# Attention tiles dealt to the steps between score rows by column count

### What is the reference?

```python
def one_block(args):
    qi, qc = args
    sc = jnp.einsum('bhqd,bhkd->bhqk', qi, k).astype(jnp.float32) * scale
    mask = key_chunk[None, :] <= qc[:, None]
    sc = jnp.where(mask, sc, -jnp.inf)
    p = jax.nn.softmax(sc, axis=-1).astype(v.dtype)
    return jnp.einsum('bhqk,bhkd->bhqd', p, v)
```

### What does the change do?

The tiles of a group keep their order. Before, a step took an equal number of them; now a tile goes to the step in which the middle of its columns falls, when the group's columns are divided equally.

```diff
+    def columns(b, j):
+        return TPB - max(0, j - TPB * b)
+
     def dealt(some, n):
-        return [some[i * len(some) // n:(i + 1) * len(some) // n] for i in range(n)]
+        whole, done, parts = sum(columns(*tile) for tile in some), 0, [[] for _ in range(n)]
+        for tile in some:
+            parts[(2 * done + columns(*tile)) * n // (2 * whole)].append(tile)
+            done += columns(*tile)
+        return parts
```

### What does the profiler show before the change?

One profiled execution on the slowest core, in us unless ns is written; L12 is line 12 of the kernel. 1 busy time (PEld: TensorE's weight loads), 2 busy tenths in 40 slices (PEclk: granted clock), 3 DMA queues, 4 the chain that ended last, 5 costly groups with the idle time before them and its releaser, 6 DMA issues. The chain is left out here.

```text
span 2768.8 us, 34309 instructions
## 1 busy us (share of the span) xinstructions
PE 2424.0 (88%) x11680; PEld 1937.1 (70%) x11680; DVE 1125.1 (41%) x2016; ACT 911.6 (33%) x1676; POOL 425.7 (15%) x248
## 2 busy tenths in 40 slices
PE   7999999999698998899766967989998984799898
PEld 5888887787466766676554856777777773577787
DVE  5000000000333334333247754667766775645543
ACT  6111110011232333232343113555555554434332
POOL 2222241230111111111015210000000000502210
PEclk9999999999789999998887986999989997999999
DMA  4222222221222222222365443221122204645642
GB/s 168 79 73 68 80 72 77 83 83 45 75 72 76 70 70 72 80 64 69 112 212 142 120 125 91 62 59 34 32 60 59 61 8 142 205 137 152 197 137 76
DMA packets 228715, 256.05 MB, mean 92 GB/s; under 512 B 60272, under 2 KB 159344, under 8 KB 223728
## 3 DMA queue, kind: packets, MB, share of 16 engines
q1 hardware_dynamic: 203888, 208.11, 26.3%
q10 hardware_dynamic: 23616, 43.00, 4.1%
q0 software_dynamic: 1152, 4.19, 0.5%
HBM read 157.21 MB, written 98.04 MB: 92 GB/s over the span
## 5 line engine op out<-in xcount | busy, mean ns | idle before, releaser
L66 PE MATMUL bankD<-hT_hi,d_w_hi 128*128 128x512 f32 x512 | 240.0, 469 | 12.5 <-POOL d_w_lo L606 12.5
L1543 ACT ACTIVATE pT<-turn 128x512 fp32r<-128x512 f32 (+1 forms) x320 | 158.8, 532 | 258.4 <-PE turn L1669 258.1
L1600 DVE TENSOR_TENSOR pT<-turn,pT 128x512 fp32r<-128x512 f32 (+1 forms) x320 | 184.2, 606 | 96.2 <-ACT pT L1543 95.1
L1584 DVE TENSOR_REDUCE chunk_max<-scores 128x1 f32<-128x512 f32 (+2 forms) x320 | 186.8, 607 | 83.0 <-PE scores L1655 56.2
L67 PE MATMUL bankD<-hT_lo,d_w_hi 128*128 128x512 f32 x512 | 213.0, 416 | 0.0
L68 PE MATMUL bankD<-hT_hi,d_w_lo 128*128 128x512 f32 x512 | 212.7, 415 | 0.0
L66 PE MATMUL bankA<-hT_hi,w_hi 128*128 128x512 f32 x544 | 212.2, 390 | 0.0
L68 PE MATMUL bankA<-hT_hi,w_lo 128*128 128x512 f32 x544 | 211.7, 389 | 0.0
L67 PE MATMUL bankA<-hT_lo,w_hi 128*128 128x512 f32 x544 | 211.6, 389 | 0.0
L66 PE MATMUL scores<-k_sb,q_sb 96*128 96x512 f32 (+2 forms) x320 | 135.0, 422 | 77.5 <-ACT probs L1533 40.2
L331 DVE TENSOR_TENSOR v_raw<-bankA,v_raw 128x512 fp32r<-128x512 f32 x16 | 11.0, 691 | 447.3 <-ACT v_raw L289 447.3
(11 more groups left out here) (224 smaller groups left out, 5036.3 us busy)
## 6 DMA issues: line engine op xcount, KB each, us to landing
projT<-stage ACTq DMA_DIRECT2D x68, 256.0 KB, 2.4
projT<-d_stage ACTq DMA_DIRECT2D x64, 256.0 KB, 2.4
e_l_in<-projT SPq DMA_DIRECT2D x64, 256.0 KB, 4.5
qT<-out_b SPq DMA_DIRECT2D x64, 192.0 KB, 2.2
q_sb<-qT SPq DMA_DIRECT2D x16, 768.0 KB, 10.3
w_raw<-in_w_in_dram SPq DMA_DIRECT2D x16, 512.0 KB, 4.4
hgTok<-v_raw SPq DMA_DIRECT2D x16, 512.0 KB, 2.6
gateTok<-stage ACTq DMA_DIRECT2D x32, 256.0 KB, 2.0
```

Source lines behind the costliest of these rows:

```text
L66: pe.matmul(out, a_hi, b_hi, start=first, stop=False)
L1543: act.activation(pT[:, at % RING, 0, r0 * P:], turn[:, TURN_AT[tile] % 3, r0 * P:], ACT.Copy)\
L1584: dve.reduce_max(chunk_max[:, c:c + 1], scores[:, s_bank(i, c), 0:width(i, c)], AX.X)\
L1600: dve.tensor_tensor(pT[:, at % RING, 1, r0 * P:], turn[:, TURN_AT[tile] % 3, r0 * P:], pT[:, at % RING, 0, r0 * P:].bitcast(F32), ALU.subt ...
```

### How fast was the old version?

| | before |
|---|---|
| time, median of 3 runs | 2764.9 us (2763.38 to 2768.29) |
| the profiled execution's own time | 2770.54 us |
| its span | 2768.8 us |
| PE busy | 2424.0 us (88%) |
| DVE busy | 1125.1 us (41%) |
| ACT busy | 911.6 us (33%) |
| attention, 1778 to 1856 us (78 us, one head's length): PE, DVE, ACT busy | 70.33, 54.50, 43.08 us |
| mean granted TensorE clock of that stretch | 0.92 |

### What was predicted before the run?

TensorE was taken to bound attention, so only its waits counted: 1.5 us a head, 12 us for eight heads, partly hidden to about 10 us. Forecast 2775 us, between 2766 and 2785; slower by over 0.2% given 0.71.

### What happened to the run time?

Change in run time: +0.95%.

The changed kernel takes 2786.96 us (median of 11 runs, 2771.81 to 2796.77), the kernel before 2760.67 us (median of 11, 2751.93 to 2768.29). The ratio is 1.0095, interval 1.0074 to 1.0116: 26 us slower, between 20 and 32. Runs of one kernel differ by some 10 us either way, so a single profile, here of 2788.1 us, is read for its parts and not for its total; the profiled execution of before, of 2770.54 us, was longer than any of these 11 runs.

A forecast was written before the change was run, and what follows sets the result against it.

The forecast's parts named there:

- only TensorE's waits count: Attention: TensorE is busy about 70.3 of a head's 78 us; the change removes no transposes or value matmuls, only moves them.
- the granted clock: TensorE's clock, 0.92 over a head, could shift with the gaps, either way; no size was given.
- A stop before the fourth tile of steps 11 and 15: Fourth transpose needs the first tile's low part, made after the row's maxima; TensorE stands about 0.85 us.
- the gaps behind steps 12 and 15: Waits of 1.78 and 1.57 us for ScalarE's exponential hardly fill; step 15's stop mostly replaces its gap, net +0.15 us.
- The longer wait for the accumulator's copy in step 10: Step 10 loses four columns in front of the copy, whose 0.70 us wait grows by about 0.4 us.
- The new wait of 0.3 us in step 13: Step 13, with four columns fewer, makes TensorE wait about 0.3 us.
- The tail of the head: With more work to cover the copies, the tail gives back about 0.2 us a head.
- The sum of waits: Per head 0.85 + 0.15 + 0.4 + 0.3 - 0.2 = 1.5 us; 12 us for eight heads.
- partly hidden: Of the 12 us for eight heads, part was taken as hidden, leaving about 10 us.

### Why the change was slower, and by more than forecast

The forecast was slower, 2775 us with a range of 2766 to 2785, from about 10 us of new waits of TensorE; measured were 2786.96 us, 26 us above the kernel before. The main cause of the measured outcome has two halves of nearly equal size. In the profiles the attention stage grew by 24.2 us: TensorE's idle time by 13.1 us, from 59.59 to 72.66, and the busy time of its same 2944 matmuls by 11.1 us, from 577.87 to 588.97, more than half of that because more of them ran at 1.2 GHz (117.6 us busy at that clock before, 130.1 after). The forecast had the first half and left the second out. (TensorE takes a head in 16 steps, named by their score row, from 8 to 15 and then 0 to 7; each has the scores of one row, the transposes of some tiles and the value matmuls of the tiles of the step before. ScalarE copies the high part of a turned tile, VectorE subtracts it for the low part.)

That only TensorE's waits count: this is the step that failed. It said of the granted clock that it could shift either way and put nothing into the sum for it. Two runs show that moving work between steps costs time by the clock with next to no waits. With only the tiles of block 3 dealt by columns the kernel took 12.2 us more, while idle time in the stage went from 59.59 to 59.34 us and busy time from 577.87 to 588.20. With a single tile moved from the last step but one of a head, which is left with one, to the last, and all else as before, it took 23.8 us more, idle time 3.0 us longer and busy time 18.4 us.

A stop before the fourth tile of steps 11 and 15, estimated at 0.85 us: the stop came, a little longer, but not by the chain that was named. The forecast's own terms make 0.73 us and not 0.85: the low part beginning 1.23 us after the transposes and taking 0.65, less 1.15 for the transposes of three tiles; they measured 1.40, 0.69 and 1.20. Three banks hold turned tiles, and the fourth transpose needs VectorE's low part of the first; the trace has 16 such stops of 0.86 to 0.95 us, 15.0 us together. The forecast let that low part wait for the row's maxima. In all 16 stops it started 0.03 us behind ScalarE's high part of the same tile, when the maxima had been done for 0.13 us. That the stops are a part of the loss is supported by turning the fourth tile after the value matmuls: the stops went, idle time fell to 66.45 us and the kernel was 17.4 us slower than before in place of 26, though the two intervals (1.0040 to 1.0086 and 1.0074 to 1.0116) overlap. Not all of the stops' time returned, since the score rows then waited 6.5 us longer.

That the gaps behind steps 12 and 15 would not fill: right. Behind step 12 TensorE waited 1.78 us before and after, because the accumulator's copy comes ahead of the exponential and moves with the value matmuls. In step 15 the 1.57 us became 0.94 us before the fourth tile and 0.56 us behind it, 0.07 less in all where 0.15 more was forecast. With the tiles of block 2 alone dealt by columns, which makes this exchange, the kernel took 0.9989 of the time before (0.9972 to 1.0007).

The longer wait for the accumulator's copy in step 10, forecast as 0.4 us: right, 0.70 us became 1.13 us. The new wait of 0.3 us in step 13: wrong, in none of the eight heads did TensorE wait more than 0.1 us for the next score row, also not in the sixth, in which the clock was 1.00 throughout that step.

The tail of the head (its last value matmuls and the transposes of its output), which should give back 0.2 us: wrong. Its waits were 0.28, 0.72 and 0.28 us before one head and 0.40, 0.69 and 0.28 us after another.

The sum of waits was 1.5 us a head and the trace has 1.6 (13.1 us over eight heads), partly by luck. Two terms were too high, step 13 by 0.3 us and step 15 by 0.2. About as much was missing elsewhere: the tail gave nothing back (0.3), the stop in step 11 was 0.1 us longer, and in four heads the wait behind step 8, which the sum did not have, was 1.70 us in place of 1.33, with the clock still at its full level there. Calling the sum partly hidden, which took it down to 10 us, had no row behind it. Some 5 us of the longer busy time are not covered by the low clock either, and their cause is not shown.

What stays open is why the clock falls a second time in one head and not in another with the same waits. Block 3 dealt by columns had a second fall in three heads of eight, behind a wait that the kernel before has too, with a second fall in one; block 2 dealt by columns had one in four heads and lost no time, with 108.1 us busy at the low clock. Turning the fourth tile late and dealing block 3 by count took the stops and block 3's part out and still left the kernel 12.2 us slower, with 6.4 us more idle and 8.4 us more busy time. No run here steers the clock by itself.

### What carries over to other kernels?

Before evening out the work of pipelined steps, count the buffers that a step needs at once: a step with one tile more than there are banks makes the in-order engine stop until another engine has read the first, and the slowest chain up to that read (here ScalarE's high part, 0.60 us, then VectorE's low part, 0.69 us) sets how long. An even deal by columns put work into steps that were held by a chain through ScalarE, where it moved the chain along and filled nothing. And where the granted clock of the engine that bounds a stage moves between two levels, time by waits alone is not the cost of a new order: compare its busy time for the same instructions before and after, and let a forecast's range hold more busy time at the low clock (here 11.1 us of 24.2).

### What did the runs show of the hardware?

The granted clock of TensorE fell without a long stop. In the changed kernel it was 1.00 through 1865 to 1884 us, with waits of 1.13, 0.95 and 1.78 us in that stretch, and then 0.57 on average over the next 8 us, in which TensorE was busy throughout; in the kernel before it stayed at 1.00 behind the same 1.78 us wait in six heads of eight. The Trainium skill, TensorE: Matmul & The Clock Gate, A second HAM failure mode: psum-queue depth-cycling, describes such a case, in which frequent short idle times between groups of matmuls make the clock swing between its two levels and throughput is lost to it. The traces agree in the swing, with 9 low stretches before and 15 after in the attention stage (slices of 1 us); that short waits alone decide it is not shown, since block 3 alone dealt by columns brought 11 low stretches with 0.3 us less idle time.

The mean granted clock hid this: over the stage it is 0.90 before and 0.90 after. What changed is how much work fell into the low time, 130.1 us of busy time against 117.6. In the head of before, the one low stretch also held waits (13.39 us busy of the 15 after 1926 us); in the head after, TensorE was busy through both of its low stretches (8.00 of 8 us each). Between these two kernels the mean over whole runs is no guide either: 0.918 to 0.930 in the 11 runs of the changed kernel, 0.915 to 0.929 in the 41 of the kernel before that lie beside the other runs. Within one kernel it goes with the time: the shortest run of the changed kernel, 2771.81 us, had 0.930, the longest, 2796.77 us, 0.918.
